# Expert loop of a routed MoE step: where two engines load a turn's registers, and how the next expert's weight units are divided between two turns

**Profiler page.** How to read it: one execution, slowest core, us unless ns; L and a number is a source line. 1 busy time by engine, 2 the same in 40 slices (tenths; PEclk the granted TensorE clock), 3 DMA queues, 4 the chain that set the end, 5 groups by cost and what they waited for, 6 DMA issues and landing times.

```text
span 3022.0 us, 55854 instructions
## 1 busy us (share of the span) xinstructions
PE 2628.7 (87%) x11778; PEld 2010.7 (67%) x11779; DVE 1747.3 (58%) x3601; ACT 1061.0 (35%) x2214; POOL 908.4 (30%) x1175
## 2 busy tenths in 40 slices
PE   6898898888888639999999999999999999999960
PEld 1175665565567417877788787778787788888850
DVE  1026886787787654255554566666655554445537
ACT  1021222222211213244443455555544443444422
POOL 0022213413431432322233233332333332333326
PEclk9999898988896769999999999999999999999985
DMA  7961001011001316469787699898987777777785
GB/s 263 335 243 42 36 35 56 28 36 55 28 15 41 124 46 169 107 187 267 222 235 193 182 268 277 233 277 264 270 243 222 193 228 208 194 188 216 194 252 196
DMA packets 255946, 519.11 MB, mean 172 GB/s; under 512 B 18238, under 2 KB 154391, under 8 KB 255732
## 3 DMA queue, kind: packets, MB, share of 16 engines
q1 hardware_dynamic: 199108, 327.34, 31.5%
q0 software_dynamic: 56768, 191.00, 26.3%
HBM read 387.00 MB, written 131.99 MB: 172 GB/s over the span
## 4 chain that ended last, share of the span: by engine, by line
PE 60%; issue 11%; DVE 10%; POOL 7%; ACT 4%; DMA 4%; ACTq 3%; DVEq 1%; SPq 0%; POOLq 0%
PE zb L1497 28%; PE mx L1497 13%; DVE mx L925 5%; PE zb L1331 4%; PE tp L1510 4%; POOL list_d L529 4%; PE mx L1353 4%; PE zb L1295 2%; ACT b_wh L811 2%; DMA b_big<-in_w_ada 2%; PE zb L1446 1%; DVE b_wl L1190 1%; PE ly L1543 1%; POOL b_pa L502 1%; DMA b_win<-in_w_down 1%
## 5 line engine op out<-in xcount | busy, mean ns | idle before, releaser
L1497 PE MATMUL zb<-b_wh,b_xh 128*128 (+1 forms) x1456 | 588.6, 404 | 32.4 <-DVE b_wl L1190 28.9
L615 POOL DMA_INDIRECT acc_d<-b_ob,b_sidx x180 | 301.7, 1676 | 1014.0 <-DVE b_ob L1215 505.2
L1497 PE MATMUL zb<-b_wh,b_xl 128*128 (+1 forms) x1456 | 573.9, 394 | 0.0
L1497 PE MATMUL zb<-b_wl,b_xh 128*128 (+1 forms) x1456 | 573.3, 394 | 0.0
L1190 DVE TENSOR_TENSOR b_wl<-b_win,b_wh (+1 forms) x780 | 481.3, 686 | 157.7 <-ACT b_wh L811 157.7
L811 ACT CAST b_wh<-b_win (+1 forms) x780 | 419.7, 621 | 154.4 <-issue 93.4
L925 DVE SCALAR_TENSOR_TENSOR mx<-b_a_buf,b_wdw,mx 128x256 f32<-128x256 f32 x928 | 364.2, 485 | 0.0
L1331 PE MATMUL zb<-b_hT,b_win 128*128 128x256 f32 x1536 | 343.1, 386 | 0.8 <-DVE b_mrow L885 0.8
L1497 PEld LDWEIGHTS zb<-b_wh,b_xh 128*128 128x128 f32 x1456 | 276.7, 190 | 87.5 <-issue 35.1
L1331 PEld LDWEIGHTS zb<-b_hT,b_win 128*128 128x128 f32 x1536 | 296.9, 194 | 46.2 <-ACT b_mixP L674 1.7
L1167 DVE SCALAR_TENSOR_TENSOR b_hh<-b_sgx,b_lt,zb 128x256 f32<-128x256 f32 x181 | 86.8, 479 | 414.5 <-ACT b_sgx L796 413.7
(11 more groups left out here) (250 smaller groups left out, 3108.1 us busy)
## 6 DMA issues: line engine op xcount, KB each, us to landing
b_win<-in_w_gate SPq DMA_DIRECT2D x64, 1024.0 KB
b_win<-in_w_up SPq DMA_DIRECT2D x64, 1024.0 KB
b_win<-in_w_down SPq DMA_DIRECT2D x64, 1024.0 KB
b_big<-in_w_ada SPq DMA_DIRECT2D x12, 2048.0 KB, 9.3
acc_d<-b_x1b SPq DMA_DIRECT2D x1, 9216.0 KB, 34.7
b_xin<-in_x_prompt SPq DMA_DIRECT2D x16, 512.0 KB, 3.2
b_big<-in_w_ada_final SPq DMA_DIRECT2D x4, 2048.0 KB, 8.0
b_xres<-in_x_prompt SPq DMA_DIRECT2D x16, 512.0 KB
```

What stands on the lines that cost most here:

```text
L615: G.indirect_dma_start(acc_d, bass.IndirectOffsetOnAxis(ap=sidx[i][:, 0:1], axis=0), ob[i][:], None, compute_op=ALU.add).then_inc(S["scatb ...
L1497: last = M.matmul(o, lhs, rhs, start=(first and n == 0), stop=(final and n == len(terms) - 1))
```

**Timings so far.**

| | before |
|---|---|
| time, median of 3 executions | 3030.04 us (3022.71 to 3031.14) |
| span of the profiled execution | 3022.0 us |
| TensorE matmul busy | 2628.7 us (87%) |
| VectorE busy | 1747.3 us (58%) |
| ScalarE busy | 1061.0 us (35%) |
| GpSimd busy | 908.4 us (30%) |
| mean granted TensorE clock | 0.929 |

**Reference program.**

```python
def routed_experts(hf, idx, wts, w_gate, w_up, w_down):
    ...
    def one_block(args):
        tok_b, gate_b, e = args
        xb = xpad[tok_b]                                        # (128, 1024)
        hb = jax.nn.silu(xb @ w_gate[e]) * (xb @ w_up[e])       # (128, 256)
        return (hb @ w_down[e]) * gate_b[:, None]               # (128, 1024)
    out = lax.map(one_block, (tok.reshape(n_blocks, EXPERT_BLOCK), gate.reshape(n_blocks, EXPERT_BLOCK), block_e))
    return jax.ops.segment_sum(out.reshape(P, D), tok, num_segments=T + 1)[:T]
```

**Patch.** On ScalarE and VectorE the loads of a turn's registers from the table stand at the head of the turn: ahead of the wait for the gate and up product, in place of after the rows' split. VectorE's load of the column number moves out of `hidden` to the same place. Of the next expert's 12 units, six are split in the turn that begins an expert and six in the turn after it, where eight and four were; units 6 and 7 of gate and up change their turn. Order and sizes of all other work stay.

```diff
+UF = UW // 2
...
         act.wait_ge(S["w_landed"], 96)
-        round_w(1, range(UG))
+        round_w(1, range(UF))
...
-                silu(b, j)
-                gx(b + 1)
                 sn = act.value_load(btab[0:1, 2, ds(b, 1)], min_val=0, max_val=1)
                 begins = act.value_load(btab[0:1, 3, ds(b, 1)], min_val=0, max_val=1)
                 goes_on = act.value_load(btab[0:1, 4, ds(b, 1)], min_val=0, max_val=1)
+                silu(b, j)
+                gx(b + 1)
                 with act.If(begins > 0):
                     landed.wait(S["w_landed"])
-                    round_w(sn, range(UG))
+                    round_w(sn, range(UF))
...
                 with act.If(goes_on > 0):
-                    round_w(sn, range(UG, UW))
+                    round_w(sn, range(UF, UW))
...
-        def hidden(b, j):
-
-            col = dve.value_load(btab[0:1, 0, ds(b, 1)], min_val=0, max_val=PADCOL)
+        def hidden(b, j, col):
+
...
-        rounded = Goal(dve, "dve_rounded", UW + UG + 1, 1)
+        rounded = Goal(dve, "dve_rounded", UW + UF + 1, 1)
...
-                dve.wait_ge(S["ht_filled"], b)
-                hidden(b, j)
-                gx(b + 1)
                 sn = dve.value_load(btab[0:1, 2, ds(b, 1)], min_val=0, max_val=1)
                 begins = dve.value_load(btab[0:1, 3, ds(b, 1)], min_val=0, max_val=1)
                 goes_on = dve.value_load(btab[0:1, 4, ds(b, 1)], min_val=0, max_val=1)
+                col = dve.value_load(btab[0:1, 0, ds(b, 1)], min_val=0, max_val=PADCOL)
+                dve.wait_ge(S["ht_filled"], b)
+                hidden(b, j, col)
+                gx(b + 1)
                 with dve.If(begins > 0):
-                    rest_w(sn, range(UG))
+                    rest_w(sn, range(UF))
...
                 with dve.If(goes_on > 0):
-                    rest_w(sn, range(UG, UW))
+                    rest_w(sn, range(UF, UW))
```

More of the change, by code:

```diff
@@ L1196, in _ @@
         dve.wait_ge(S["table_in"], 16)
-        hidden(0, 0)
+        hidden(0, 0, dve.value_load(btab[0:1, 0, 0:1], min_val=0, max_val=PADCOL))
         gx(1)
-        rest_w(1, range(UG))
+        rest_w(1, range(UF))
         ht(0)
```

**Effect.** Slower: a run takes 3.0% more time than it did.

The kernel became slower: 3118.94 us in the median (3108.71 to 3126.75) against 3029.24 us, a ratio of 1.030 (95% interval 1.028 to 1.033). The forecast was 3003 us, 0.9% faster.

A forecast was written before the change was run, and what follows sets the result against it. The prediction took TensorE as the bound in the expert loop, running almost without a gap. Its terms, 29 + 9 - 6 - 5 = 27 us less, gave 3003 us, range 2990 to 3020.

The forecast's parts named there:

- 0.2 to 0.3 us with the signal, perhaps 26 times: 6 us: Two-block experts, TensorE's second half of gate and up: waiting for units 6 and 7 gives back 6 us.
- 29 us for the hidden rows: Turns that begin an expert, ahead of the down product: nearly all of TensorE's 29 us wait for hidden rows' rest goes.
- 9 us in experts of one block: Ahead of gate and up: the wait for weights shrinks by the register loads alone, about 1 us nine times.
- 5 us for weights that land later: Buffers come free 1.2 us later and ScalarE already waits 19.3 us for weights; 5 us taken as loss.
- The rival that was written down: Short experts: weight loads set the pace, 1.2 us later in 30 turns, giving 3042 us; slower 0.05.

**Why the prediction was wrong.**

**The main cause.** The kernel went from 3029.24 to 3118.94 us because the next expert's weight units 6 and 7 are now made in the second turn of an expert, where, in two-block experts, gate and up already needs them. TensorE then waits in the middle of gate and up, its sequencer is held there, and it has only twelve matmuls, about 3.0 us, to cover their own issue (some 0.9 us) and the four table loads at the head of the next turn. The loads, some 0.75 us each with their register operations, came out from under the matmuls: TensorE's idle ahead of the next transposes rose from 1.9 to 80.7 us, of which 69.6 us stand behind the waits in the middle. Part of this is that loads also became slower: 66 of TensorE's 644 in the loop took over 0.5 us, against 5 before, and in the 35 turns with such a wait what they took beyond their usual 0.30 us sums to 27 us. The six-and-six split alone took 3117.04 us, the loads at the head alone 2987.87 us; with the whole change and two of the four loads taken from TensorE, it took 3019.98 us and that idle was 7.0 us.

**What failed.** The prediction charged "0.2 to 0.3 us with the signal, perhaps 26 times: 6 us" for the second half of gate and up waiting for units 6 and 7. The wait itself came out as forecast: in two-block experts it occurred 26 times and summed to 6.2 us. The step that failed was to take a wait for its own length, as if TensorE went on afterwards as it had been going: behind these 26 waits it stood idle for another 55.5 us, and for 14.1 us behind nine such waits in experts of one block, which the prediction left out. The kernel's stream held four table loads whose time was hidden only while the sequencer was ahead of the array, and the trace of before held the number: in an undisturbed turn the last of their register operations began at 1982.5 us and gate and up ended at 1983.26. After the change the transposes followed 0.4 us behind the start of that last operation, so the margin was about 0.4 us, an estimate. A stop in the middle used up more: from the end of the wait the sequencer took 4.0 us to the transposes (1936.87 to 1940.89), and the twelve matmuls 3.0. Moving the wait 1.4 us later removed nearly all waits for weights (6 left of 41), but left 82.8 us of idle and 3089.59 us: the moment at which the sequencer is released counts, not whether the array is seen to wait.

The split has a cost beyond the bare loads, too. With two loads on TensorE the whole change is still 32 us slower than the loads at the head alone with four (3019.98 against 2987.87 us), and TensorE's idle time in the loop is 56.6 us against 34.4. Most of that difference is in two waits: 24.5 us for weights against 18.0, and 22.4 us for the rows' rests against 9.4.

**Longer matmul time and a slower clock came on top.** Matmul busy time in the loop rose though the work is the same. This view sums the expert loop, for the kernel before, then after, then after with two table loads (stretch; its length; busy time of the engines; near the end the granted clock, as a share of 2.4 GHz):

```profile
1330.00:2921.00 1591.00, 1531.95 (x7430) 1262.48 (x7428) 898.27 (x1546) 756.49 (x1543) 497.38 (x645) 0.99 0.81 230
```

```profile
1330.00:3016.00 1686.00, 1569.83 (x7450) 1269.73 (x7448) 905.28 (x1553) 758.64 (x1553) 523.19 (x645) 0.98 0.79 218
```

```profile
1330.00:2917.00 1587.00, 1530.43 (x7406) 1248.78 (x7405) 891.00 (x1537) 747.86 (x1537) 522.18 (x645) 1.00 0.81 229
```

Busy time is 37.9 us longer with the change and back with two loads taken away. In the clock's records of the loop, stretches at 1.2 GHz sum to 23.9 us before, 58.0 after and 10.2 with two loads; half of 58.0 - 23.9 is 17 us, so the clock explains up to 17 of the 37.9 us. Twelve matmuls beside a gap also count longer, 3.0 us where half of an undisturbed run of 24 (5.47 us) is 2.7, some 0.26 us more; with 85 more gaps (130 against 45) that would make 22 us. The two together are enough for the 37.9 us, but the 22 us are an estimate from these rows that no run shows. The balance closes: the four waits of TensorE sum to 116.1 us against 60.7 before, 55.4 more, and 55.4 + 37.9 = 93.3 of the 95.2 us that the span grew.

**What held.** The gains were forecast at 29 us for the hidden rows, from both parts together, and 9 us in experts of one block, 38 us in all. The loads at the head alone gave 37 us (ratio 0.987), and the wait for the hidden rows, 29.0 us, went entirely with them, so the two units less in the first turn were not needed for it. It is gone with the split alone as well, so the whole change could not take it away twice. In experts of one block the match is partly luck: from one start of the SiLU to the next, their nine turns took 117.2 us against 125.9, 8.7 us less against 9 forecast; but with the loads alone they took 112.7, 13.2 us less, of which the split took some back.

**What was charged and did not come.** 5 us for weights that land later: ScalarE's waits for the weight DMA, 19.3 us before, do not occur in the loop after. They do with the split alone, 45.2 us, so the charge was not empty in itself. The rival that was written down, loads of weights setting the pace in short experts, would have given 3042 us, but is not what happened in the whole change; the outcome lay beyond the range by a mechanism that the prediction did not have.

**What the loads at the head cost.** VectorE's four loads now follow the last unit of the turn before and precede the hidden rows. TensorE waits for `b_xl` 9.4 us with the loads alone and 17.3 us with the whole change, where six units end that turn in place of four. One of these loads took 1.89 us ahead of such a wait (1960.82 us, line 1208); what of the growth belongs to which was not taken apart. With the loads alone it is a smaller cost than their gain.

**What to carry to other kernels.**

A wait put into the middle of a long run of matmuls cost its own length here, 6.2 us in 26 turns, and behind it 55.5 us more, of work that the sequencer had been hiding under that run: look up when the next turn's register loads and branches end beside the matmuls that cover them, and take the difference as the margin. "issue" as the releaser of idle time behind such a wait can mean that the engine's own control stream is the bound: its sequencer's records tell. Here two loads fewer took the idle from 80.7 to 7.0 us, where a later wait left 82.8. When a change does two things that both look useful, the time of each alone tells more than their sum: here one was 1.3% faster and the other 3.0% slower, and both together were 3.0% slower again.

**What the runs showed of the hardware that was not expected.**

Some register loads took up to 6.5 times their usual 0.30 us (1.97 us at most), most of them while GpSimd issued a gather. In the kernel after, 1986 to 1994 us, TensorE's two loads on line 1515 took 0.31 and 1.33 us, and GpSimd's timeline shows the gather (`b_xg`) over the same time as the long one, which ran from 1988.88 to 1990.21 us:

```profile
L1515 PEldq TENSOR_LOAD <-b_btab x2: 307/820/1334, 1988.9 to 1991.5; - x2
```

```profile
1988.92 1.24 POOL L575 DMA_INDIRECT b_xg<-hf_d,b_gidx  x1 [0.81 <-POOL b_gidx L595]
```

The idle at that place was 2.44 us, and after it the clock fell. The chain of waits, and the granted clock of the stretches around it (the third number from the end; 0.61 is a mixture of both levels):

```profile
1987.64 3.01 PE zb L1498 x12
1990.65 2.44 issue
1993.09 1.25 PE tp L1511 x8
1994.34 4.20 PE mx L1498 x12
```

```profile
1985.00:1990.00 5.00, 4.76 (x21) 3.63 (x20) 4.38 (x8) 3.53 (x8) 3.08 (x3) 1.00 0.53 110
1990.00:1993.00 3.00, 0.65 (x3) 0.19 (x1) 0.01 (x1) 0.38 (x1) 0.34 (x2) 1.00 1.03 260
1993.00:1997.00 4.00, 3.91 (x15) 3.34 (x16) 3.02 (x6) 3.21 (x7) 0.00 (x0) 0.61 1.05 354
```

The twelve matmuls of the down product took 4.20 us; at 1951.30 us they took 2.77. Counted over the table loads of TensorE, ScalarE and VectorE in this kernel, 142 of the 184 that overlap a gather in time take over 0.5 us, and 14 of the 1797 that do not; in the kernel before it is 88 of 260 and 23 of 1721. So an overlap often goes with a slow load, but not always. No run moved the gather, so that the gather is the cause is not shown.
